# The closing normalisation of a two-block forward pass: the weights of the last norm applied during the last product, its common factor applied to four chunks at once, and the result stored in four transfers

## Chip, cores and metric

The kernel runs on one core of a Trainium2 chip. The metric is device time in microseconds (us), the median over executions of the whole kernel.

## What is computed

Two blocks of a language model run one after the other on 256 tokens of width 2048, in float32. The second block ends in a feed-forward part whose second product (width 5632 to 2048) is added to the residual `x`, and then the whole result is normalised. Cut to what matters here:

```python
def rmsnorm_2(x, g):
    x32 = x.astype(jnp.float32)
    y = x32 * lax.rsqrt(jnp.mean(x32 * x32, axis=-1, keepdims=True) + EPS)
    return (y * g.astype(jnp.float32)).astype(x.dtype)

# second_block, end
h = rmsnorm_2(x, norm_mlp[l])
x = x + conv_ffn(h, w_up[l], conv_w[l], conv_b[l], w_down[l])
return rmsnorm_2(x, norm_final)
```

Each output is the product of three numbers: `x`, a weight `g` that depends on the feature, and a factor that depends on the token and needs the sum of squares over all features of that token.

## The kernel before

**Layout.** Everything is kept transposed: features lie on the 128 partitions, tokens along the free dimension. `x` is 16 chunks (`NC_D`) of 128 features by 256 tokens (`S`). The norm's weight is then one number per partition and chunk (`pcol("norm_final_2", c)`), and the token's factor is one 128x256 tile, the same for every chunk (`rstd`, which is `tmp[3]`). `qy` is the output's buffer, 16 KB per partition; in memory the output has the same order, (128, 16, 256).

**Products.** Every weight is split into a high and a low float32r part. Weights stream in as *units* into `w_raw`, which has two slots. For each half of a unit ScalarE writes the high part (L1002), VectorE the low part (L1531), and TensorE multiplies: high part against both parts of the input (L542, 512 columns), low part against the high part of the input (L548, 256 columns). `hi_ready` and `lo_ready` release TensorE, `half_done` frees the slots of the split weights, `lo_ready` frees `w_raw` for SyncE's next load (L337).

**The last product** is FD1: 16 chunks of two units each, a unit being 11 blocks of 128x128 (halves of 6 and 5). At the end of a chunk VectorE adds the two halves of the accumulator to `x` (L2134, L2135, in `join_x`), which counts up `acc_free`; ScalarE then squares the chunk into `tmp` (L1425, in `square_x`), and GpSimd adds it to `sq_sum` (L418). ScalarE's order within a chunk is: the splits of two units, then the square of the chunk just finished.

**The tail.** TensorE sums the squares over the partitions by a product with ones (L635, and L637 for the last square), ScalarE takes the square root (L1049), VectorE the reciprocal (L1550). Then VectorE runs a loop of 8 passes with two instructions each that write the 16 chunks of `qy` (L2196), each counting `x_new` up by one, and SyncE stores `qy` whole (L396) and waits until it has landed. An instruction that needs the result of the one before it on the same engine waits for it by a semaphore (`Link`).

Of the kernel before, what the change touches and what calls it, by code (L numbers as in the profile page):

```python
# [21 lines left out]
ALU = mybir.AluOpType  # L22
ACT = mybir.ActivationFunctionType
AX = mybir.AxisListType

P = 128
S = 256
D = 2048
NC_D = D // P
# [77 lines left out]
def program(nc, dram):  # L107
    with ExitStack() as ctx:
# [107 lines left out]
        def sem(name):  # L216
            return ctx.enter_context(nc.semaphore(name))

        def pcol(name, c, width=1):
            return par[:, bass.ds(PARAM_COLS[name] + c, width)]  # L220
# [21 lines left out]
        x_new = sem("x_new")  # L242
# [73 lines left out]
        o2_ready = sem("o2_ready")  # L316
        o2_hi = sem("o2_hi")
        o2_free = sem("o2_free")
        out_stored = sem("out_stored")
        dve_link, act_link = sem("dve_link"), sem("act_link")  # L320

# [7 lines left out]
        @block.sync  # L329
        def _(sp):  # L330
            for k in range(4):
                sp.dma_start(x[:, 4 * k:4 * k + 4, :], dram["xt"][:, 4 * k:4 * k + 4, :]).then_inc(x_landed[k], 16)

            def load_unit(name, i, s, subs):

                sp.wait_ge(lo_ready, 2 * U0[name] + 2 + 4 * i + 2 * s)
                sp.dma_start(w_raw[:, s, 0:subs * P], dram["w_" + name][2 * i + s]).then_inc(w_landed[s], 16)  # L337

            def load(name, lo, hi, subs):
                with sp.Fori(lo, hi) as i:  # L340
                    for s in range(2):
                        load_unit(name, i, s, subs)

            def load_bias(buf, e, slot, head):

                base = bias_rows[head]
                for blk, (c0, n) in enumerate([(0, P), (P, S)]):
                    src = bass.AP(base.tensor, base.offset + (S - 1 - P * blk), [[511, P], [1, n]])
                    sp.dma_start(buf[:, slot, c0:c0 + n], src).then_inc(bias_landed[e], 16)

            bias_buf = [bias_a, bias_b]

            def load_biases(job0, head0, slots, t, e):
                sp.wait_ge(s2_read, job0 + 2 * t + e + 1)
                for g in range(slots):
                    load_bias(bias_buf[e], e, g, head0 + 4 * g + 2 * t + e)

            for name, n, subs in STREAM:
                if name == "O":
                    sp.wait_ge(o1_free, 1 + NC_D)  # L360
                    sp.dma_start(onehot[:], dram["onehot"]).then_inc(late_landed, 16)
                    sp.dma_start(table[0:32, :], dram["table"]).then_inc(late_landed, 16)
                if name == "A2":

                    sp.wait_ge(bias_stored, 512)
                    sp.wait_ge(std_ready, 5)
                    with sp.Fori(0, n // 2) as i:
                        for e in range(2):
                            load_unit(name, i, e, subs)
                            load_biases(JOB_C, 20, 1, i, e)  # L370
                elif name == "VAB":
                    load(name, 0, 2, subs)
                    for e in range(2):
                        load_biases(JOB_A, 0, 3, 0, e)
                    load(name, 2, n // 2, subs)
                elif name == "OC":

                    load(name, 0, 1, subs)
                    for e in range(2):
                        load_biases(JOB_A, 0, 3, 1, e)  # L380
                    load(name, 1, 5, subs)
                    for e in range(2):
                        load_biases(JOB_B, 12, 1, 0, e)
                    load(name, 5, n // 2, subs)
                elif name == "OA":
                    load(name, 0, 1, subs)
                    with sp.Fori(0, 3) as t:
                        for e in range(2):
                            for s in range(2):
                                load_unit(name, 2 * t + e + 1, s, subs)  # L390
                            load_biases(JOB_B, 12, 1, t + 1, e)
                    load(name, 7, 8, subs)
                else:
                    load(name, 0, n // 2, subs)
            sp.wait_ge(x_new, 48)
            sp.dma_start(dram["out"], qy[:]).then_inc(out_stored, 16)  # L396
            sp.wait_ge(out_stored, 16)


        @block.gpsimd  # L400
# [560 lines left out]
        def run_pairs(eng, name, trips, body, peel=False, link=None, per=0):  # L961

            lo = 0
            odd_end = next_subs(name) != subs_of[name]

            def one(i, n):
                if link:
                    link.begin(i, per)
                body(i, n)

            if peel:
                one(0, subs_of[name])
                lo = 1
            with eng.Fori(lo, trips - 1 if odd_end else trips) as i:
                one(i, subs_of[name])
            if odd_end:
                one(trips - 1, next_subs(name))
            if link:
                link.end(trips)
# [3 lines left out]
        def _(act):  # L983
# [436 lines left out]
            def square_x(name, c, s, gain=None):  # L1420
                act.wait_ge(ss_step, n_sq[0] + c + 1)
                act.wait_ge(acc_free, 2 + T0[name] + c + 1)
                if gain:
                    act.activation(f_hi[:, c, :], x[:, c, :], ACT.Identity, scale=pcol(gain, c)).then_inc(h_hi_ready, 1)
                act.activation(tmp[s][:, 0:S], x[:, c, :], ACT.Square).then_inc(sq_ready, 1)  # L1425
# [12 lines left out]
            for hx in range(2):  # L1438
                name = f"FU{hx}"

                def low_copy(i, s):
                    act.wait_ge(half_done, units_done(U0[name] + 2 * i + s))
                    act.wait_ge(acc_free, T0[name] + 2 * i + s + 1)
                    act.activation(low[:, s, :], PS[:, s, S:2 * S], ACT.Copy).then_inc(low_ready, 1)  # L1444

                def silu(i):
                    act.wait_ge(av_ready, n_v + i + 1)
                    act.activation(tmp[5][:, 0:S], tmp[4][:, 0:S], ACT.Silu).then_inc(silu_ready, 1)

                def hidden_hi(i):  # L1450
                    act.wait_ge(uv_ready, n_v + i + 1)
                    act.activation(u_hi[:, i, :], tmp[2][:, 0:S], ACT.Copy).then_inc(u_hi_ready, 1)

                def body(i, n):

                    first = isinstance(i, int) and i == 0
                    next_hi(U0[name] // 2 + i, 0, SUB)
                    if first and hx == 0:
                        deviation()
                        act.preload_act_table(ACT.Silu)  # L1460
                    if not first:
                        silu(i - 1)
                    low_copy(i, 0)
                    next_hi(U0[name] // 2 + i, 1, n)
                    if not first:
                        hidden_hi(i - 1)
                    low_copy(i, 1)
                run_pairs(act, name, FF2_H, body, peel=True)
                silu(FF2_H - 1)
                hidden_hi(FF2_H - 1)  # L1470
                n_v += FF2_H
                if hx == 0:
                    def body(i, n):
                        for s in range(2):
                            pair = U0["FD0"] // 2 + 2 * i + s
                            next_hi(pair, 0, DN2_SUB)
                            next_hi(pair, 1, n if s else DN2_SUB)
                    run_pairs(act, "FD0", 8, body)
                else:
                    act.preload_act_table(ACT.Sqrt)  # L1480

                    def body(i, n):
                        for s in range(2):
                            pair = U0["FD1"] // 2 + 2 * i + s
                            next_hi(pair, 0, DN2_SUB)
                            next_hi(pair, 1, n if s else DN2_SUB)
                            square_x("FD1", 2 * i + s, s)
                    run_pairs(act, "FD1", 8, body)
                    n_sq[0] += NC_D
            deviation()  # L1490
# [3 lines left out]
        def _(dve):  # L1494
# [695 lines left out]


            inverse_deviation()
            with dve.Fori(0, NC_D // 2) as i:
                for s in range(2):
                    c = 2 * i + s
                    stt(qy[:, c, :], x[:, c, :], pcol("norm_final_2", c), rstd, ALU.mult, ALU.mult).then_inc(x_new, 1)  # L2196


def shape_constants():
# [116 lines left out]
```

## Time and profile before

| | |
|---|---|
| median of 3 runs | 2939.89 us (2938.72 to 2939.92) |
| span of the profiled execution, first to last instruction | 2935.3 us |
| the median above that span | 4.6 us |
| TensorE matmul busy | 2812.5 us (96%) |
| VectorE busy | 1987.0 us (68%) |
| ScalarE busy | 1328.8 us (45%) |
| GpSimd busy | 125.9 us (4%) |
| granted TensorE clock, mean | 0.985 |

The profile gives times from the start of the span, which is the profiled execution's own time; what lies between it and the timed median is outside the program's instructions. Of the span the stretch from 2794 is the last product, the one from 2917 the tail.

### The profile page before, as it was taken

The numbers are of one execution on the slowest core, as the hardware profiler recorded it, in microseconds if no ns is written. First come the engines' busy times: TensorE is split into PE (matmuls) and PEld (weight loads), VectorE is DVE, ScalarE is ACT, GpSimd is POOL, SyncE is SP. The second block draws the span as 40 slices with busy tenths as digits, with TensorE's granted clock in tenths as the row PEclk, the third lists the DMA queues.
The fourth block names the chain that finished last, engine by engine and source line by source line (L and its number), as shares of the span: only waits on it lengthen the run. The fifth ranks groups of instructions, "written<-read, shape, count | busy, mean of one in ns | idle before, by whom it ended". The sixth has DMA issues, their size and how long they took to land.

```text
span 2935.3 us, 51422 instructions
## 1 busy us (share of the span) xinstructions
PE 2812.5 (96%) x16426; PEld 2438.6 (83%) x16426; DVE 1987.0 (68%) x3244; ACT 1328.8 (45%) x2139; POOL 125.9 (4%) x196
## 2 busy tenths in 40 slices
PE   5999899999998999999999899999889999999997
PEld 4887788888886888888888698788778888888886
DVE  6887767766757775457755645755578885688855
ACT  4554445554444444334443444444354444444443
POOL 0002000000010000000000000000010000000000
PEclk9999999999999999999999899999999999999999
DMA  4543444445553556656655344344355555555554
GB/s 151 179 167 141 159 160 156 156 158 184 187 191 115 186 186 217 216 195 209 207 200 188 143 159 167 106 152 130 112 161 190 186 180 184 194 187 187 186 172 154
DMA packets 87098, 503.29 MB, mean 171 GB/s; under 512 B 10213, under 2 KB 18693, under 8 KB 35803
## 3 DMA queue, kind: packets, MB, share of 16 engines
q1 hardware_dynamic: 83468, 491.05, 47.9%
q0 software_dynamic: 2992, 10.86, 1.3%
q8 instruction: 36, 0.59, 0.1%
q10 hardware_dynamic: 576, 0.58, 0.1%
q14 instruction: 26, 0.21, 0.0%
HBM read 500.29 MB, written 10.55 MB: 174 GB/s over the span
## 4 chain that ended last, share of the span: by engine, by line
PE 78%; DVE 9%; issue 6%; ACT 4%; DMA 1%; DVEq 1%; ACTq 1%; SPq 0%
PE PS L542 45%; PE PS L548 23%; ACT w L1002 2%; DVE w L1531 2%; DVE tmp L1542 2%; PE PS L622 1%; PE PS L623 1%; PE PS L624 1%; PE PS L559 1%; PE PS L801 1%; PE PS L793 1%; DMA w_raw<-in_w_OB 1%; PE PS L561 1%; PE PS L560 1%; DVE tmp L1887 0%
## 5 line engine op out<-in xcount | busy, mean ns | idle before, releaser
L1531 DVE TENSOR_TENSOR w<-w_raw,w 128x1024 fp32r<-128x1024 f32 (+3 forms) x1020 | 1105.1, 1120 | 423.5 <-ACT w L1002 421.1
L1002 ACT ACTIVATE w<-w_raw 128x1024 fp32r<-128x1024 f32 (+3 forms) x1020 | 945.6, 965 | 382.1 <-PE PS L548 210.9
L542 PE MATMUL PS<-h,w 128*128 128x512 f32 x3104 | 813.4, 403 | 33.8 <-ACT w L1002 14.7
L542 PEld LDWEIGHTS PS<-h,w 128*128 128x128 f32 x3104 | 564.5, 191 | 171.6 <-issue 30.2
L548 PEld LDWEIGHTS PS<-h,w 128*128 128x128 f32 x3104 | 426.6, 192 | 31.4
L542 PE MATMUL PS<-u,w 128*128 128x512 f32 x1728 | 440.8, 393 | 5.2 <-ACT w L1002 5.2
L548 PE MATMUL PS<-h,w 128*128 128x256 f32 x3104 | 435.4, 283 | 0.0
L542 PEld LDWEIGHTS PS<-u,w 128*128 128x128 f32 x1728 | 308.2, 189 | 58.3 <-ACT w L1002 5.8
L542 PE MATMUL PS<-f,w 128*128 128x512 f32 x1408 | 353.1, 392 | 2.8 <-issue 2.8
L542 PEld LDWEIGHTS PS<-f,w 128*128 128x128 f32 x1408 | 253.3, 189 | 48.7 <-issue 2.9
L548 PEld LDWEIGHTS PS<-u,w 128*128 128x128 f32 x1728 | 241.0, 190 | 21.0
L548 PE MATMUL PS<-u,w 128*128 128x256 f32 x1728 | 247.1, 282 | 0.0
L548 PEld LDWEIGHTS PS<-f,w 128*128 128x128 f32 x1408 | 192.1, 190 | 13.7
L548 PE MATMUL PS<-f,w 128*128 128x256 f32 x1408 | 196.3, 282 | 0.0
L1444 ACT ACTIVATE low<-PS 128x256 f32<-128x256 f32 x88 | 33.9, 385 | 211.6 <-PE PS L548 211.6
L542 PE MATMUL PS<-d,w 128*128 128x512 f32 x512 | 128.5, 393 | 0.6 <-ACT w L1002 0.6
L1234 ACT ACTIVATE u<-tmp 128x256 f32 (+1 forms) x64 | 26.7, 418 | 215.5 <-DVE tmp L1887 215.5
L1542 DVE TENSOR_REDUCE tmp<-PS 128x256 f32<-128x512 f32 x131 | 89.8, 686 | 35.4 <-PE PS L548 33.2
L542 PEld LDWEIGHTS PS<-d,w 128*128 128x128 f32 x512 | 92.0, 189 | 17.6 <-issue 0.9
L622 PE MATMUL PS<-w,h 128*128 128x256 f32 x256 | 74.9, 293 | 5.4 <-DVE tmp L1542 5.4
L623 PE MATMUL PS<-w,h 128*128 128x256 f32 x256 | 74.1, 289 | 0.0
L548 PEld LDWEIGHTS PS<-d,w 128*128 128x128 f32 x512 | 69.8, 190 | 5.0
(271 smaller groups left out, 2533.7 us busy)
## 6 DMA issues: line engine op xcount, KB each, us to landing
w_raw<-in_w_FU SPq DMA_DIRECT2D x88, 1024.0 KB, 4.7
w_raw<-in_w_UP SPq DMA_DIRECT2D x64, 1024.0 KB, 4.8
w_raw<-in_w_DN SPq DMA_DIRECT2D x64, 1024.0 KB, 4.8
w_raw<-in_w_FD SPq DMA_DIRECT2D x64, 704.0 KB, 4.1
w_raw<-in_w_G SPq DMA_DIRECT2D x32, 1024.0 KB, 4.8
w_raw<-in_w_Q SPq DMA_DIRECT2D x18, 1024.0 KB, 4.8
w_raw<-in_w_X SPq DMA_DIRECT2D x16, 1024.0 KB, 4.7
w_raw<-in_w_Y SPq DMA_DIRECT2D x16, 1024.0 KB, 4.8
```

The lines of the kernel that those rows point to most:

```text
L542: pe.matmul(PS[:, bank, :], w_hi[:, 2 * s + hf, k * P:(k + 1) * P], rhs[:, k0 + k].rearrange("p a b -> p (a b)"), start=start and k == 0, ...
L548: mm = pe.matmul(PS[:, bank, S:2 * S], w_lo[:, 2 * s + hf, k * P:(k + 1) * P], rhs[:, k0 + k, 0, :], start=False, stop=stop and k == n - 1)
L559: pe.matmul(acc, w0, r[:, 0, :], start=start and k == 0, stop=False)
L560: pe.matmul(acc, w0, r[:, 1, :], start=False, stop=False)
L561: mm = pe.matmul(acc, w1, r[:, 0, :], start=False, stop=last)
L622: pe.matmul(acc, a0, w0, start=c == 0, stop=False)
L623: pe.matmul(acc, a0, w1, start=False, stop=False)
L624: mm = pe.matmul(acc, a1, w0, start=False, stop=c == NC_D - 1)
L1002: act.activation(w_hi[:, 2 * s + hf, 0:n * P], w_raw[:, s, off * P:(off + n) * P], ACT.Copy)\
L1444: act.activation(low[:, s, :], PS[:, s, S:2 * S], ACT.Copy).then_inc(low_ready, 1)
L1531: tt(w_lo[:, slot, 0:n * P], w_raw[:, s, off * P:(off + n) * P], w_hi[:, slot, 0:n * P].bitcast(F32), ALU.subtract).then_inc(lo_ready, 1)
L1542: return dve.tensor_reduce(out, PS[:, s, :].rearrange("p (a b) -> p b a", a=2), AX.X, ALU.add)
```

## The change

The 16 instructions on VectorE that multiplied `x` by weight and factor together are taken apart. ScalarE multiplies each chunk by the norm's weights into `qy`, right behind the chunk's square, during FD1; it counts a new semaphore, `out_scaled`. After the reciprocal VectorE multiplies four chunks at a time by the factor (read again for each chunk), and SyncE stores each group of four chunks by a transfer of its own.

```diff
@@ SyncE
-            sp.wait_ge(x_new, 48)
-            sp.dma_start(dram["out"], qy[:]).then_inc(out_stored, 16)
-            sp.wait_ge(out_stored, 16)
+            for g in range(4):
+                own = slice(4 * g, 4 * g + 4)
+                sp.wait_ge(x_new, 32 + 4 * g + 4)
+                sp.dma_start(dram["out"][:, own, :], qy[:, own, :]).then_inc(out_stored, 16)
+            sp.wait_ge(out_stored, 64)
@@ ScalarE, the body of FD1
                             square_x("FD1", 2 * i + s, s)
+                            act.activation(qy[:, 2 * i + s, :], x[:, 2 * i + s, :], ACT.Identity,
+                                           scale=pcol("norm_final_2", 2 * i + s)).then_inc(out_scaled, 1)
@@ VectorE, the tail
             inverse_deviation()
-            with dve.Fori(0, NC_D // 2) as i:
-                for s in range(2):
-                    c = 2 * i + s
-                    stt(qy[:, c, :], x[:, c, :], pcol("norm_final_2", c), rstd, ALU.mult, ALU.mult).then_inc(x_new, 1)
+            dve.wait_ge(out_scaled, NC_D)
+            for g in range(4):
+                own = slice(4 * g, 4 * g + 4)
+                tt(qy[:, own, :], qy[:, own, :], windows(tmp[3], 0, P, 0, [[0, 4], [1, S]]), ALU.mult).then_inc(x_new, 4)
```

In the order of instructions it shows in two places. The first is ScalarE at the end of the program, the last two chunks of FD1 and the tail; `w_50` is the split weight, `tmp_96` and `tmp_97` hold the squares. Before:

```order
L1002 ACTIVATE w_50<-w_raw 128x768
L1002 ACTIVATE w_50<-w_raw 128x640
L1425 ACTIVATE tmp_96<-x 128x256
L1002 ACTIVATE w_50<-w_raw 128x768
L1002 ACTIVATE w_50<-w_raw 128x640
L1425 ACTIVATE tmp_97<-x 128x256
L1049 ACTIVATE tmp_98<-PS,eps 128x256
```

And of the change, from the same place on:

```order
L1005 ACTIVATE w_50<-w_raw 128x768
L1005 ACTIVATE w_50<-w_raw 128x640
L1428 ACTIVATE tmp_96<-x 128x256
L1491 ACTIVATE qy<-x,par 128x256
L1005 ACTIVATE w_50<-w_raw 128x768
L1005 ACTIVATE w_50<-w_raw 128x640
L1428 ACTIVATE tmp_97<-x 128x256
L1491 ACTIVATE qy<-x,par 128x256
L1052 ACTIVATE tmp_98<-PS,eps 128x256
```

Each chunk has one instruction more, between its square and the next unit's split; the last of them stands between the last square and the square root.

The second place is the end of VectorE's program, from the last chunk's two additions on (`tmp_99` is the factor). Before, a loop that runs 8 times:

```order
L2134 TENSOR_TENSOR x<-PS,x 128x256
L2135 TENSOR_TENSOR x<-PS,x 128x256
L1550 RECIPROCAL tmp_99<-tmp_98 128x256
L2193 UNCONDITIONAL_BRANCH
L2193 ISA
L2196 ISA
L2196 SCALAR_TENSOR_TENSOR qy<-x,par,tmp_99 128x256
L2196 ISA x2
L2196 SCALAR_TENSOR_TENSOR qy<-x,par,tmp_99 128x256
L2193 REGISTER_ALU
L2193 COMPARE_AND_BRANCH
```

And of the change:

```order
L1536 TENSOR_TENSOR w_50<-w_raw,w_50 128x640
L2139 TENSOR_TENSOR x<-PS,x 128x256
L2140 TENSOR_TENSOR x<-PS,x 128x256
L1555 RECIPROCAL tmp_99<-tmp_98 128x256
L2201 TENSOR_TENSOR qy<-qy,tmp_99 128x1024 x4
L108 UNCONDITIONAL_BRANCH
```

The loop with its register and branch instructions is gone, and four instructions of 1024 columns stand in a row behind the reciprocal.

## Rows read from the trace of the kernel before

**Rows 1.** The profile's page: span, busy time, and the chain that ended last.
```profile
span 2935.3 us, 51422 instructions
...
PE 78%; DVE 9%; issue 6%; ACT 4%; DMA 1%; DVEq 1%; ACTq 1%; SPq 0%
```

**Rows 2.** Busy time by stretch: us, then each engine's busy us.
```profile
2794.00:2917.00 123.00, 120.45 (x689) 105.44 (x688) 65.93 (x94) 53.14 (x80) 10.75 (x15) 1.00 0.51 170
...
2928.60:2935.30 6.70, 0.00 (x0) 0.00 (x0) 0.00 (x0) 0.00 (x0) 0.00 (x0) 0.50 0.74 313
```

**Rows 3.** Waits in the last product: us in total, times, longest.
```profile
ACT tmp L1425 <- DVE x L2135: 52.8, 15, 4.2
...
PE PS L542 <- ACT w L1002: 2.5, 1, 2.5
```

**Rows 4.** Timeline of one chunk's end in FD1: start, us, engine, instructions.
```profile
2872.22 0.42 ACT L1425 ACTIVATE tmp<-x 128x256 f32 x1 [4.22 <-DVE x L2135]
...
2872.65 1.48 ACT L1002 ACTIVATE w<-w_raw 128x768 fp32r<-128x768 f32 x2
...
2874.61 1.24 PEld L542 LDWEIGHTS PS<-u,w 128*128 128x128 f32 x6
```

**Rows 5.** Timeline of the first chunk's end in FD1.
```profile
2803.49 1.48 ACT L1002 ACTIVATE w<-w_raw 128x768 fp32r<-128x768 f32 x2 [0.24 <-DMA w_raw<-in_w_FD]
...
2805.25 0.78 PEld L542 LDWEIGHTS PS<-u,w 128*128 128x128 f32 x4
```

**Rows 6.** ScalarE's groups by shape in the OB product, and FD1's table load.
```profile
L1424 ACT ACTIVATE f<-x,par x12 | 6.0, 498 | 1.3 <-DVE x L2135 1.3
L1425 ACT ACTIVATE tmp<-x 128x256 f32 x12 | 4.8, 402 | 0.0
...
L1480 ACT ACT_TABLE_LOAD x1 | 1.3, 1283 | 0.0
```

**Rows 7.** Timeline of the tail.
```profile
2918.29 0.42 ACT L1425 ACTIVATE tmp<-x 128x256 f32<-128x256 f32 x1 [5.93 <-DVE x L2135]
2918.76 0.70 PE L637 MATMUL PS<-tmp,ones 128*128 128x256 f32 x2 [1.05 <-ACT tmp L1425]
2919.49 0.47 ACT L1049 ACTIVATE tmp<-PS,eps 128x256 f32<-128x256 f32 x1 [0.79 <-PE PS L637]
2920.00 1.75 DVE L1550 RECIPROCAL tmp<-tmp 128x256 f32<-128x256 f32 x1 [1.81 <-ACT tmp L1049]
2922.12 6.44 DVE L2196 SCALAR_TENSOR_TENSOR qy<-x,par,tmp 128x256 f32 x16 [0.37 <-DVE tmp L1550]
2928.59 0.35 SPq L396 DMA_DIRECT2D out<-qy  x1
```

**Rows 8.** VectorE's timeline in FU1: two 1024-column instructions back to back.
```profile
2744.26 2.35 DVE L1531 TENSOR_TENSOR w<-w_raw,w 128x1024 fp32r<-128x1024 f32 x2
2746.53 0.42 DVE L2154 TENSOR_TENSOR u<-tmp,u 128x256 f32 x1
```

**Rows 9.** DMA issues: KB each, median us from issue to landing.
```profile
w_raw<-in_w_FD SPq DMA_DIRECT2D x64, 704.0 KB, 4.1
...
w_raw<-in_w_OC SPq DMA_DIRECT2D x16, 384.0 KB, 3.1
...
out<-qy SPq DMA_DIRECT2D x1, 2048.0 KB, 6.3
...
bias_line<-rows POOLq DMA_DIRECT2D x3, 8.0 KB, 1.7
```

**Rows 10.** Stretches of the final store: us, engines, clock, DMA share, GB/s.
```profile
2930.00:2931.00 1.00, 0.00 (x0) 0.00 (x0) 0.00 (x0) 0.00 (x0) 0.00 (x0) 0.50 1.26 524
...
2929.25:2934.00 4.75, 0.00 (x0) 0.00 (x0) 0.00 (x0) 0.00 (x0) 0.00 (x0) 0.50 1.04 442
```

**Rows 11.** Timeline of SyncE, the end of one stretch of loads in FD1.
```profile
2882.95 0.33 SPq L337 DMA_DIRECT2D w_raw<-in_w_FD  x1
2884.80 0.34 SPq L337 DMA_DIRECT2D w_raw<-in_w_FD  x1
```

More of the change, by code:

```diff
@@ L318, in program @@
         o2_free = sem("o2_free")
+        out_scaled = sem("out_scaled")
         out_stored = sem("out_stored")
```

## The prediction

> **What bounds the kernel now.** I read the page first: TensorE makes up 78% of the chain that ended last, and the whole span is 2935.3 us [rows 1]. So the kernel as a whole is bound by its products, and a change that leaves them alone can only win in a place where TensorE has nothing to do. The busy time by stretch shows where that is [rows 2]. In the last product, 2794 to 2917, TensorE is busy 120.45 of 123 us, ScalarE only 53. From 2917 on TensorE has almost nothing to do, and in the last 6.7 us no engine works at all: the output is being stored. The timeline of the tail [rows 7] has what lies between: sums, root and reciprocal, and then VectorE alone in its loop. The change adds work to the first stretch and takes from the loop and the store, 13.5 us together. In numbers: the reciprocal ends at 2921.75, the loop's first instruction starts at 2922.12 and the last ends at 2928.56, the store is issued at 2928.59 and lands 6.3 us later [rows 9], at 2934.9. The span ends 0.4 us behind the landing.
>
> **The added work on ScalarE.** Sixteen instructions are added, one behind each chunk's square. The nearest row is the same operation in the OB product, a 128x256 multiplication by a column of `par`: 498 ns, and beside it the square takes 402 [rows 6]. Next to a square it adds 0.40 to 0.50 us to ScalarE's line. What is queued behind it is the split of the next unit. In the chunk shown, the square ends at 2872.64 and the split starts at 2872.65, so the split moves by the full amount. The two halves take 1.48 us, the first (6 of 11 blocks) about 0.81, so it is ready at 2873.46; TensorE loads it at 2874.61 [rows 4]. That is 1.15 us of slack, and 0.65 to 0.75 is left. The low part is wanted later still, since TensorE first goes through the six blocks of the high part, each 512 columns wide. The tightest chunk is the first of FD1: split from 2803.49, ready at 2804.30, wanted at 2805.25, slack 0.95 us [rows 5]. The split there was waiting 0.24 us for its load, which eats part of the delay. The delay cannot add up from chunk to chunk, since ScalarE stands idle before every square, 52.8 us over 15 of them [rows 3]; and TensorE waits for a split once in this product, 2.5 us, where in the other chunks it does not wait at all. The loads of `w_raw` follow VectorE's split and are issued up to 0.5 us later; they take 4.1 us (median) and a slot is loaded once per chunk of 7.7 us (123 us by 16), so a load that takes 4.1 and two splits of about 0.8 on either engine leave it a microsecond or two. So I take 0 for the product. The cover is TensorE's own time on the unit before; without it each chunk would cost 0.4 to 0.5 us, 8 us in all, which is the outer bound of this term; it belongs to the third rival.
>
> **The last of the sixteen** stands between the last square and the square root. The square ends at 2918.71, the multiplication by 2919.2; the sum over partitions that the root waits for ends at 2919.46 [rows 7]. It is hidden with 0.25 us to spare. The new wait of VectorE on `out_scaled` is then met 2.5 us before the reciprocal ends; behind it are only the four products, and nothing waits.
>
> **The four products.** Before, VectorE needed 2928.56 - 2921.75 = 6.81 us: 0.37 for the loop's entry and 6.44 for sixteen instructions, 0.40 each. Now it needs four of 1024 columns. The nearest row is a product-like instruction of the same width: two in a row take 2.35 us, and the next starts 2.27 us after the first, so 1.13 us each and 0.09 for the last one's end [rows 8]. Four: 4.61 us. The reciprocal's result must be waited for: the 0.37 before the loop is the upper bound, with the branch and register instructions of the loop's entry in it, and 0.03, the step from the end of the loop to the store's issue, is the lower; I take 0.1, since no branch is left. So the four end at 2923.07, 2924.20, 2925.33 and 2926.46. The last word is written 2.1 us earlier, and the first quarter is ready at 2923.07, 5.5 us before anything could be stored until now.
>
> **The four stores.** A trace row for a 512 KB store does not exist, so I bound it. The one store of 2048 KB is issued at 2928.59, its data run from 2929.25 to 2934.0, and it lands at 2934.9 [rows 9, 10]: 0.66 us ahead of the data, 4.75 us of data at 442 GB/s, 0.9 behind them. A quarter is 1.19 us of data. VectorE delivers one each 1.13 us, so the DMA engines run without a gap from the first issue on (2923.12): data from 2923.78, four times 1.19 without a pause, 2928.54, landing at 2929.44. From the last issue, 2926.51, it is 2.9 us to there; the smallest store on the page takes 1.7 us [rows 9], and 1.7 plus 1.19 gives the same. The upper bound is by loads: 384 KB in 3.1 and 704 KB in 4.1 us give 3.5 for 512 KB, hence 2930.0; and if the four run at the 328 GB/s that these two rows have between them (320 KB in 1.0 us), data take 6.4 us and land at 2931.1. The lower bound is the fastest stretch of the store, 524 GB/s [rows 10], 1.0 us per quarter: then VectorE's pace sets it, and the last quarter lands at 2926.51 + 0.66 + 1.0 + 0.9 = 2929.07. I take 2929.6, near the store's own rate, because that is the only row that writes `qy` to memory, with a little for four starts. SyncE's issue takes 0.35 us each, well under 1.13.
>
> **The sum.** Landing at 2929.6 for 2934.9: 5.3 us less, of which 2.1 are VectorE's and 3.2 are the storing that now lies beside it. Of the span, 2935.3 becomes 2930.0; the median of the runs shown stands 4.6 us above the span, and that does not change. 2939.9 - 5.3 = 2934.6 us, or 0.18%. A change of 0.2%, 5.9 us, is about what a measurement of this kernel can tell from none, so the forecast lies just inside it.
>
> The Trainium skill has a rule that speaks against such a split: its page "DMA: Bandwidth & Descriptors", section "Measured (HBM→SBUF, 128 partitions, SWDGE, issued from GpSimd)", says to batch transfers to at least 1 MiB for three quarters of the peak rate. Its figure for one transfer (section "Anatomy of one DMA — SWDGE (gpsimd) path") is 2.0 us and the bytes at 436 GB/s, by which, as an estimate, one store is 6.8 us and a quarter 3.2; four that did not overlap would be 12.8. By that, issued from 2923.12, they would land at 2935.9, a microsecond later than the one store does now. The trace has 6.3 us where that figure gives 6.8, and it shows no split store; what a split does here is the second rival below.
>
> **Rivals.**
> - *Everything at its better end.* The last quarter lands at 2929.1, VectorE's start comes 0.05 earlier, and the saving is 5.9 us or more: 2933.7, faster by over 0.2%. For it speaks that the store ran for a whole microsecond at 524 GB/s; against it the mean of 442 [rows 10]. It is decided by the spread of the runs too, 1.2 us over three. 0.30.
> - *The stores do not overlap, or drain far below the one store's rate.* If each waited for the landing before it, four times 2.85 from 2923.12 end at 2934.5: 2939.5, no change. Against it: two loads are issued 1.85 us apart on this queue with 4.1 us to landing each [rows 9, 11], so the queue holds several. At 328 GB/s the saving is 3.8 us, 2936.1. 0.10 together, all within 0.2%.
> - *The added work hits TensorE.* It happens if ScalarE's line grows by more than 0.95 to 1.15 us per chunk. The plain instruction is half of that. But if the multiplication and the square wanted different tables, each chunk would load two, 1.283 us each [rows 6]: 3.0 us more, 1.85 beyond the slack, in 15 chunks 28 us: 2963, slower. Against it: in the OB product the two functions alternate 16 times and the rows show no table load between. 0.04.
> - The forecast itself, 2934.0 to 2936: 0.56.
>
> **The numbers.** The likeliest case gives 2934.6. The better case lies 1 us below with the runs' spread around it, the slow stores up to 2936.1 and 2939.5. The range 2932.9 to 2936.9 leaves out the table loads, stores in series, and half of the outer fringe on each side. Faster by over 0.2%: 0.33 (the better case and a part of the forecast's edge); slower: 0.04; within: 0.63.
>
> **What the profile of the changed kernel would show.** Right: no new wait of TensorE in FD1 and a product that ends at 2917 as before; the root at 2919.5; four products from about 2921.85, 1.13 apart; four stores 1.13 apart, the first at 2923.1; the span at 2930.0. Wrong, by step: a TensorE wait on L1005 after a square, the split's slack misread; a root later than 2919.5, the last multiplication uncovered; products slower than 1.13, the factor read again costs something; a last store that takes over 3.5 us from issue to landing, the stores' rate.

## The result, and the profile after

| | before | changed |
|---|---|---|
| median of 20 runs each | 2937.78 us (2935.22 to 2941.39) | 2933.58 us (2929.53 to 2935.84) |
| ratio, 95% interval | | 0.9982 (0.9976 to 0.9989) |
| span of the profiled execution | 2935.3 us | 2932.0 us |
| start of the reciprocal to the end of the span | 15.3 us | 10.0 us |

The kernel became faster by 0.18%, and the interval leaves 1 out. The forecast was 2934.6 us, a saving of 5.3 us or 0.18%. The medians above differ by 4.2 us and the ratio stands for 5.3 (0.0018 of 2938), with 3.2 to 7.1 as its interval; both are noisy measures of a few microseconds. The last line of the table is the sharp one, since everything that the change takes away lies in that stretch, and one profile gives it to a tenth: 15.3 - 10.0 = 5.3 us. The 4.6 us that the tables of before put between the span and the median are not all outside the program's instructions. Every execution on record has 1.7 to 1.9 us there (2932.0 and 2933.8 in the changed kernel's profile); the other 2.8 us are the profiled execution of before, which was shorter than the median of the three timed ones.

The timeline of the tail of the changed kernel (start, us, engine, line and operation, count, idle time before it) answers to [rows 7]:

```profile
2920.27 0.42 ACT L1428 ACTIVATE tmp<-x 128x256 f32<-128x256 f32 x1 [5.53 <-DVE x L2140]
2920.59 0.49 ACT L1491 ACTIVATE qy<-x,par 128x256 f32<-128x256 f32 x1
...
2920.73 0.70 PE L640 MATMUL PS<-tmp,ones 128*128 128x256 f32 x2 [1.05 <-ACT tmp L1428]
2921.47 0.47 ACT L1052 ACTIVATE tmp<-PS,eps 128x256 f32<-128x256 f32 x1 [0.39 <-PE PS L640]
2921.98 1.75 DVE L1555 RECIPROCAL tmp<-tmp 128x256 f32<-128x256 f32 x1 [1.81 <-ACT tmp L1052]
2923.82 4.63 DVE L2201 TENSOR_TENSOR qy<-qy,tmp 128x1024 f32<-128x1024 f32 x4
2925.07 3.74 SPq L399 DMA_DIRECT2D out<-qy  x4
```

Read it from top to bottom against the forecast. The last multiplication on ScalarE ends at 2921.08, the sum over partitions at 2921.43, and the root starts at 2921.47, 0.04 behind the sum, just as before (2919.46 and 2919.49): the added instruction is hidden. From the reciprocal's end (2923.73) to the first product are 0.09 us, where the loop's entry had taken 0.37. The four products take 4.63 us in place of 4.61 expected. The first store goes out at 2925.07, 3.09 us behind the reciprocal's start (3.12 expected). In shorter stretches the timeline of SyncE shows the four issues one by one, 1.13 to 1.14 us apart:

```profile
2925.07 0.35 SPq L399 DMA_DIRECT2D out<-qy  x1
2926.21 0.35 SPq L399 DMA_DIRECT2D out<-qy  x1
2927.35 0.33 SPq L399 DMA_DIRECT2D out<-qy  x1
2928.48 0.33 SPq L399 DMA_DIRECT2D out<-qy  x1
```

What the stores then do is in two views. The DMA issues (KB each, median us from issue to landing) answer to [rows 9]; the stretches (length, five engines, granted clock, DMA share, GB/s) to [rows 10]:

```profile
out<-qy SPq DMA_DIRECT2D x4, 512.0 KB, 2.9
```

```profile
2925.75:2926.00 0.25, 0.00 (x0) 0.00 (x0) 0.25 (x1) 0.00 (x0) 0.00 (x0) 0.50 0.41 164
2926.00:2927.00 1.00, 0.00 (x0) 0.00 (x0) 1.00 (x2) 0.00 (x0) 0.00 (x0) 0.50 1.00 401
...
2929.00:2930.00 1.00, 0.00 (x0) 0.00 (x0) 0.00 (x0) 0.00 (x0) 0.00 (x0) 0.50 1.03 406
2930.00:2931.00 1.00, 0.00 (x0) 0.00 (x0) 0.00 (x0) 0.00 (x0) 0.00 (x0) 0.50 1.01 406
```

From 2926 to 2931 the DMA engines are full at 401 to 414 GB/s: once the first store has begun, they never run dry, and the last packet ends at 2931.26, 2.8 us after the last issue. So it is the data that set the end from there on, not VectorE: a quarter, 512 KB or 524,288 bytes, takes 1.29 us at 406 GB/s, and VectorE delivers one each 1.13.

In the last product nothing new is waited for. These are TensorE's waits in the changed kernel, with the length of each in all, how often, and the longest, and they answer to [rows 3]:

```profile
PEld PS L545 <- ACT w L1005: 2.8, 1, 2.8
PE PS L545 <- ACT w L1005: 2.5, 1, 2.5
```

Still the reciprocal of this profile starts 2.0 us later than in the kernel before (2921.98 and 2920.00), which is why the two spans differ by 3.3 and not by 5.3. Of that, 0.64 us had come about before FD1 began (2798.17 for 2797.53), and 1.34 in FD1's first unit, ahead of the first added instruction at 2805.13. The stretches of that place show what happened, first in the changed kernel and then in the one before (the columns are those above; the clock is the third number from the right):

```profile
2797.00:2799.00 2.00, 0.83 (x2) 0.74 (x3) 0.85 (x1) 1.99 (x4) 0.00 (x0) 0.69 0.00 0
2799.00:2801.00 2.00, 2.00 (x6) 1.52 (x6) 2.00 (x4) 1.11 (x2) 0.00 (x0) 0.50 0.04 8
```

```profile
2797.00:2799.00 2.00, 1.47 (x6) 1.23 (x7) 1.49 (x2) 2.00 (x4) 0.00 (x0) 1.00 0.00 0
2799.00:2801.00 2.00, 2.00 (x13) 1.74 (x13) 1.81 (x3) 0.47 (x1) 0.00 (x0) 1.00 0.30 76
```

In both, TensorE stood idle for 2.55 us just before. In the changed kernel's execution it was then granted half its clock, the 1.2 GHz of its two levels, and got through 6 products in 2 us instead of 13. Four of the twelve profiles of this document have such a stretch here: the changed kernel, groups_22444, groups_16x1 and scale_x4. All four have the added work on ScalarE; of the eight profiles without such a stretch five have it too, and the stretch lies ahead of the first added instruction. That the change does not bring it about is likely from this and not shown; the runs with the added work alone (scale_only below) took no longer than before.

### The profile page after: what moved, and what is told of

Read it like the earlier page. It is cut to its first block, busy times and chain, and to the rows that moved or that the text cites. A ratio compares the mean times of both kernels' runs of the same rounds, so it can differ in the third digit from the quotient of the medians.

```text
span 2932.0 us, 51395 instructions
## 1 busy us (share of the span) xinstructions
PE 2812.9 (96%) x16426; PEld 2439.0 (83%) x16426; DVE 1985.4 (68%) x3232; ACT 1334.1 (46%) x2155; POOL 125.9 (4%) x196
## 4 chain that ended last, share of the span: by engine, by line
PE 78%; DVE 9%; issue 6%; ACT 4%; DMA 1%; DVEq 1%; ACTq 1%; SPq 0%
PE PS L545 45%; PE PS L551 23%; ACT w L1005 2%; DVE w L1536 2%; DVE tmp L1547 2%; PE PS L625 1%; PE PS L626 1%; PE PS L627 1%; PE PS L562 1%; PE PS L804 1%; PE PS L796 1%; DMA w_raw<-in_w_OB 1%; PE PS L564 1%; PE PS L563 1%; DVE tmp L1892 0%
## 5 line engine op out<-in xcount | busy, mean ns | idle before, releaser
L551 PEld LDWEIGHTS PS<-f,w 128*128 128x128 f32 x1408 | 192.1, 190 | 13.7
```

The lines of the kernel that those rows point to most:

```text
L551: mm = pe.matmul(PS[:, bank, S:2 * S], w_lo[:, 2 * s + hf, k * P:(k + 1) * P], rhs[:, k0 + k, 0, :], start=False, stop=stop and k == n - 1)
```

## Experiments

Each was compared with the kernel before on the same chip. Since the whole effect is 5 us and runs of one kernel spread over 6, the main reading is the stretch from the start of the reciprocal to the end of the span, and for the last product the stretch from its first product behind the 2.55 us wait to the sum over partitions. The table collects them; the texts follow.

| kernel | products by | stores | from the reciprocal on | ratio to before (95%) |
|---|---|---|---|---|
| before | loop of 16 | 1 | 15.3 us | 1 |
| changed | 4 wide | 4 | 10.0 us | 0.9982 (0.9976 to 0.9989) |
| one_store | 4 wide | 1 | 13.2 us | 0.9989 (0.9980 to 0.9998) |
| stores_only | loop of 16 | 4 | 11.6 us | 0.9992 (0.9983 to 1.0001) |
| straight_16 | 16 without loop | 4 | 11.2 us | 0.9983 (0.9974 to 0.9992) |
| stores_late | 4 wide | 4, all after the fourth wide product | 13.4 us | 0.9995 (0.9986 to 1.0004) |
| groups_22444 | 5 | 5 | 9.9 us | 0.9981 (0.9972 to 0.9990) |
| groups_8x2 | 8 | 8 | 9.8 us | 0.9983 (0.9974 to 0.9992) |
| groups_16x1 | 16 | 16 | 11.7 us | 0.9992 (0.9982 to 1.0001) |
| scale_only | loop of 16 | 1 | 15.3 us | 1.0001 (0.9992 to 1.0010) |
| scale_x2 | 4 wide | 4 | 10.0 us | 0.9981 (0.9972 to 0.9990) |
| scale_x4 | 4 wide | 4 | 10.0 us | 1.0005 (0.9996 to 1.0014) |

**The wide products alone.** In the changed kernel, the four stores are undone:

```diff
-            for g in range(4):
-                own = slice(4 * g, 4 * g + 4)
-                sp.wait_ge(x_new, 32 + 4 * g + 4)
-                sp.dma_start(dram["out"][:, own, :], qy[:, own, :]).then_inc(out_stored, 16)
-            sp.wait_ge(out_stored, 64)
+            sp.wait_ge(x_new, 48)
+            sp.dma_start(dram["out"], qy[:]).then_inc(out_stored, 16)
+            sp.wait_ge(out_stored, 16)
```

> The change with its four products kept and one store of 2048 KB after them, as before. Theory (two savings, VectorE's 2.1 us and 3.2 us of storing laid beside it): from the reciprocal's start to the span's end 13.2 us (before 15.3, with the whole change 10.0); median 2.1 us under before, ratio 0.9993. Rival (all of the saving is VectorE's): 10 us and 0.9982.

The timeline of its tail:

```profile
2920.51 1.75 DVE L1553 RECIPROCAL tmp<-tmp 128x256 f32<-128x256 f32 x1 [1.80 <-ACT tmp L1050]
2922.36 4.63 DVE L2199 TENSOR_TENSOR qy<-qy,tmp 128x1024 f32<-128x1024 f32 x4
2927.02 0.35 SPq L397 DMA_DIRECT2D out<-qy  x1
```

The store goes out 6.5 us behind the reciprocal's start instead of 8.6 and lands after 6.3 as before; the span ends at 2933.7. 13.2 us, as the theory had it: VectorE's part is 2.1 us.

**The four stores alone.** The kernel before with the change's SyncE part only (the diff above, the other way round).

> The kernel before with its loop of sixteen instructions, but four stores, each once its four chunks are counted. Nothing is added to the last product. Theory: the last store is issued where the one was, 8.6 us behind the reciprocal's start, and lands after 2.9 instead of 6.3 us, so the stretch is 11.9 us; ratio 0.9988. Rival (the stores gain nothing of their own): 15.3 us and 1.000.

```profile
2922.01 1.75 DVE L1552 RECIPROCAL tmp<-tmp 128x256 f32<-128x256 f32 x1 [1.81 <-ACT tmp L1051]
2924.13 6.44 DVE L2198 SCALAR_TENSOR_TENSOR qy<-x,par,tmp 128x256 f32 x16 [0.37 <-DVE tmp L1552]
2925.84 5.08 SPq L398 DMA_DIRECT2D out<-qy  x4
```

The span ends at 2933.6, 11.6 us behind the reciprocal's start, 0.3 better than expected, since a store that has the engines to itself (one every 1.6 us) lands after 2.6 and not after 2.9. So the stores alone save 3.7 us and the products alone 2.1; together that would be 5.8, and the change has 5.3. The missing 0.5 is the queueing seen above: with the faster products the quarters come quicker than they can be stored, and the last one lands 3.1 us behind its issue and not 2.6.

**The split without the overlap.** In the changed kernel every store waits for all products:

```diff
-                sp.wait_ge(x_new, 32 + 4 * g + 4)
+                sp.wait_ge(x_new, 48)
```

> The change, but all four stores wait until all four products are done, so that splitting the store is alone and nothing lies beside VectorE. Theory (stores on one queue overlap; the smaller pieces cost a little rate, 406 instead of 442 GB/s): the last store lands 6.7 to 7.0 us behind the first issue, and the stretch from the reciprocal's start to the span's end is 13.7 us. Rival (each store pays its 2.9 us): 11.6 us of storing, stretch 18.4.

```profile
2921.06 1.75 DVE L1555 RECIPROCAL tmp<-tmp 128x256 f32<-128x256 f32 x1 [1.81 <-ACT tmp L1052]
2927.56 2.89 SPq L399 DMA_DIRECT2D out<-qy  x4
```

The last issue starts at 2929.3, the median landing is 4.0 us after its issue, and the span ends at 2934.5: 13.4 us, against 13.2 with one store (expected 13.7). Cutting one transfer of 2048 KB into four costs 0.2 us. It is the overlap that pays, and the cut is nearly free. The trace also shows what the 0.2 us are. These are the stretches from the first data packet to the end of the last, of the one store of before, of these four, and of the eight stores of the run groups_8x2 below:

```profile
2929.43:2934.52 5.09, 0.00 (x0) 0.00 (x0) 0.00 (x0) 0.00 (x0) 0.00 (x0) 0.50 0.97 412
```

```profile
2928.41:2933.75 5.34, 0.00 (x0) 0.00 (x0) 0.00 (x0) 0.00 (x0) 0.00 (x0) 0.50 0.99 393
```

```profile
2925.89:2931.53 5.64, 0.00 (x0) 0.00 (x0) 3.34 (x6) 0.00 (x0) 0.00 (x0) 0.50 1.00 372
```

The DMA engines are full in all three (0.97 to 1.00), but the packets are of 16, 4 and 2 KB, a packet being one partition's row of the transfer, and the smaller ones go by at 393 and 372 GB/s where the large ones had 412.

**Is ScalarE's share needed?** The kernel before, its loop written out in Python, and four stores:

```diff
-            with dve.Fori(0, NC_D // 2) as i:
+            for i in range(NC_D // 2):
```

> The kernel before with its sixteen instructions written out without the loop, and four stores; nothing is added on ScalarE, no wide products. It asks what ScalarE's share of the change is worth. Theory A (the loop's branches and registers, not the width, set the pace): about 0.34 us each, as sixteen narrow products took in the run with sixteen stores, 5.5 us in all and a stretch of 10.9 us. Theory B (an instruction with two multiplications needs its 0.40 in any case): 6.4 us and 11.6, as with the loop.

```profile
2921.31 1.75 DVE L1552 RECIPROCAL tmp<-tmp 128x256 f32<-128x256 f32 x1 [1.81 <-ACT tmp L1051]
2923.09 6.42 DVE L2198 SCALAR_TENSOR_TENSOR qy<-x,par,tmp 128x256 f32<-128x256 f32 x16
2924.80 5.08 SPq L398 DMA_DIRECT2D out<-qy  x4
```

Sixteen instructions in straight code take 6.42 us, in the loop 6.44: theory B holds, the loop cost only its entry (0.03 us of gap here, 0.37 before). The stretch is 11.2 us, 0.4 below what theory B had, as the entry is gone. So 4.1 of the 5.3 us can be had without touching the last product; taking the weights out of the tail brings the other 1.2.

**Finer groups.** The groups of products and stores are changed together, here for the run with 2, 2, 4, 4, 4 chunks; the others have eight of two and sixteen of one.

```diff
+            groups = [(0, 2), (2, 4), (4, 8), (8, 12), (12, 16)]
+            for at, (lo, hi) in enumerate(groups):
+                sp.wait_ge(x_new, 32 + hi)
+                sp.dma_start(dram["out"][:, lo:hi, :], qy[:, lo:hi, :]).then_inc(out_stored, 16)
+            sp.wait_ge(out_stored, 16 * len(groups))
...
+            for lo, hi in [(0, 2), (2, 4), (4, 8), (8, 12), (12, 16)]:
+                tt(qy[:, lo:hi, :], qy[:, lo:hi, :], windows(tmp[3], 0, P, 0, [[0, hi - lo], [1, S]]), ALU.mult).then_inc(x_new, hi - lo)
```

> The change with groups of 2, 2, 4, 4 and 4 chunks for products and stores. Theory (the data engines bind, so the first issue sets the end): the first store is issued 0.55 us sooner, the second takes its 0.68 us of data, and the stretch is 9.7 us instead of 10.0. Rival (VectorE's last product sets the end): no gain, 10.0 or 0.1 more for one instruction more.

> Eight products and eight stores of two chunks. Theory (the data engines bind): first issue 0.55 us sooner, 8 times 0.66 us of data without a gap, stretch 9.5 us. Rival (VectorE binds): eight products cost 0.2 us more than four, but the last store is only 256 KB, so 9.6 to 9.8.

> Sixteen products and sixteen stores of one chunk, 128 KB each. Theory: the first issue is 0.8 us sooner, but each issue takes SyncE 0.35 to 0.5 us, so the sixteenth comes 16 times 0.45 = 7.2 us behind the product's start and the stretch is 11 us. Rival (issues are not the limit, the data are): 9.5 us.

The tails of the runs with eight and with sixteen:

```profile
2922.48 1.75 DVE L1555 RECIPROCAL tmp<-tmp 128x256 f32<-128x256 f32 x1 [1.80 <-ACT tmp L1052]
2924.32 4.90 DVE L2200 TENSOR_TENSOR qy<-qy,tmp 128x512 f32<-128x512 f32 x8
2925.04 4.54 SPq L399 DMA_DIRECT2D out<-qy  x8
```

```profile
2921.15 1.75 DVE L1555 RECIPROCAL tmp<-tmp 128x256 f32<-128x256 f32 x1 [1.80 <-ACT tmp L1052]
2922.94 5.46 DVE L2200 TENSOR_TENSOR qy<-qy,tmp 128x256 f32<-128x256 f32 x16
2923.39 7.73 SPq L399 DMA_DIRECT2D out<-qy  x16
```

With 2, 2, 4, 4, 4 the stretch is 9.9 us (9.7 expected), with eight 9.8 (9.5 expected, 9.6 to 9.8 by its rival). The first issue does come 0.53 us sooner, but only 0.1 to 0.2 of that is left at the end. For eight the stretch shown above tells where the rest went: the DMA engines never run dry (share 1.00), so the data bind, as the theory had it, but with packets of 2 KB they take 5.64 us, 0.30 more than the 5.34 of four stores. The rival had the right number for a wrong reason. With 2, 2, 4, 4, 4 the data take 5.75 us at a share of 0.92, so there the engines did stand idle for a part of it, and the starts that come sooner are mostly lost to that. With sixteen, SyncE is the limit as expected: 7.73 us for sixteen issues, one each 0.49, while VectorE is done 2.3 us before the last of them starts. 11.7 us, worse than with four stores by 1.7. None of these can be told from the change in the timed runs.

**The added work alone.** ScalarE's part of the change is kept, its result overwritten by the loop of before, and there is one store, as before (that part of the edit is not shown):

```diff
             dve.wait_ge(out_scaled, NC_D)
-            for g in range(4):
-                own = slice(4 * g, 4 * g + 4)
-                tt(qy[:, own, :], qy[:, own, :], windows(tmp[3], 0, P, 0, [[0, 4], [1, S]]), ALU.mult).then_inc(x_new, 4)
+            with dve.Fori(0, NC_D // 2) as i:
+                for s in range(2):
+                    c = 2 * i + s
+                    stt(qy[:, c, :], x[:, c, :], pcol("norm_final_2", c), rstd, ALU.mult, ALU.mult).then_inc(x_new, 1)
```

> ScalarE multiplies each chunk by the norm's weights during the last product, as in the change, and VectorE then overwrites it with the loop of before; one store. So only the added work is there. Theory (it is hidden): the last product has no new wait of TensorE, the tail is 15.3 us, ratio 1.000. Rival (it hits TensorE or the square root): product longer by up to 8 us, ratio up to 1.0027.

The first product behind the wait and the sum over partitions, of this run and of the kernel before:

```profile
2797.98 1.66 PE L543 MATMUL PS<-u,w 128*128 128x512 f32 x6 [2.55 <-ACT w L1003]
2917.53 0.60 PE L636 MATMUL PS<-sq_sum,ones 128*128 128x256 f32 x2
```

```profile
2797.53 1.67 PE L542 MATMUL PS<-u,w 128*128 128x512 f32 x6 [2.55 <-ACT w L1002]
2917.11 0.60 PE L635 MATMUL PS<-sq_sum,ones 128*128 128x256 f32 x2
```

That is 119.55 us for the last product with the added work and 119.58 without; in the run with one store, which has the same added work, it is 119.57. Zero, as costed. The time is that of before too, 1.0001. So the 1.34 us that the changed kernel's profile lost in this product are the half-clock stretch: the same added work without it costs nothing.

**How much cover there is.** The change with one or three more multiplications per chunk into buffers that nobody reads; with three it is

```diff
+                            for dest in (xr, h_hi, h_lo):
+                                act.activation(dest[:, 2 * i + s, :], x[:, 2 * i + s, :], ACT.Identity,
+                                               scale=pcol("norm_final_2", 2 * i + s))
                             act.activation(qy[:, 2 * i + s, :], x[:, 2 * i + s, :], ACT.Identity,
                                            scale=pcol("norm_final_2", 2 * i + s)).then_inc(out_scaled, 1)
```

> The change with one further multiplication per chunk on ScalarE, into a buffer that nobody reads: 0.8 us per chunk, inside the slack of 1.15 us. Theory: no new wait of TensorE in the last product, the last square root 0.1 to 0.3 us later, since two multiplications end at about the sum over partitions or just behind it; stretch from the reciprocal on 10.0 us as with the change. Rival (the slack is smaller than read): waits of 0.1 us and more in each chunk, as the run with four has them.

> The change with three further multiplications per chunk, into buffers that nobody reads, ahead of the one into qy. Theory (a slack of about 1.15 us per chunk, of which one takes 0.40): four take 1.6 us, so TensorE waits about 0.45 us in each of 15 chunks, 7 us in all, and the last square root comes 1.1 us later; time 2.5 to 4 us over before, ratio 1.001. Rival (the slack is larger, since the split waits for other things): no waits of TensorE, product as before, only the square root 1.1 us later, ratio 0.9986.

TensorE's waits with three more, from FD1's first unit on:

```profile
PEld PS L545 <- ACT w L1005: 8.2, 16, 2.8
```

and one chunk of it:

```profile
2905.22 0.49 ACT L1494 ACTIVATE qy<-x,par  x1
...
2905.62 1.46 ACT L1005 ACTIVATE w<-w_raw 128x768 fp32r<-128x768 f32 x2
...
2906.50 1.22 PEld L545 LDWEIGHTS PS<-u,w 128*128 128x128 f32 x6 [0.32 <-ACT w L1005]
```

With one more, the same row is

```profile
PEld PS L545 <- ACT w L1005: 3.1, 2, 2.8
```

which is one new wait of 0.3 us, where none was expected, and the last product takes 119.98 us, 0.4 more than before. The wait is in a chunk in which the split had first stood 0.70 us for its load. The root still follows the sum at 0.04 us, so it is not 0.1 to 0.3 late.

With three more there are 16 waits, 5.4 us more than the one of before: 14 of about 0.32 and one of 0.99, again where the split had waited for its load (0.57 us). The last product takes 127.4 us, with one half-clock stretch in it. That stretch cost 1.5 us here (the first unit took 5.49 us and not 3.98), and without it the product is 125.9, which is 6.3 longer than before (7 expected) or 0.42 for each of 15 chunks. The root came 0.8 us late (1.1 expected). So two multiplications of 0.40 are covered in 14 of 15 chunks and four in none: the slack lies between 0.8 and 1.6 us, and 1.6 less the 0.42 that TensorE lost gives 1.2, where I had read 1.15 from one chunk.

## Why the prediction was right, and where it was wrong

**The sum** was right as a whole: 5.3 us forecast, 5.3 in the profile from the reciprocal on, 0.18% both ways.

**The step that failed** is not in the mechanism but in the last step, from the sum to what kind of result it would be (within 0.2%: 0.63; faster by over 0.2%: 0.33): "A change of 0.2%, 5.9 us, is about what a measurement of this kernel can tell from none, so the forecast lies just inside it." That took a share of the time, 0.2%, for what a measurement can resolve. With 20 runs on either side the interval is 0.07% to each side, a third of it, and 5.3 us are clearly more than nothing. A forecast of 0.18% faster should have been given out as faster, not as the same with one chance in three of more. The spread of three runs, 1.2 us, had hinted at that, though the twenty then spread over 6.2; it is their number that makes the interval narrow. As to the 0.2% line itself, the measured ratio lies inside it, and the interval, 0.9976 to 0.9989, on both sides of it.

**The added work on ScalarE: right.** Read off one chunk as 0.40 to 0.50 us within 1.15 us of slack, it costs 0.40 of ScalarE's time in a slack of about 1.2, and nothing in the product.

**The last of the sixteen: right,** 0.35 us to spare for 0.25 predicted, because it follows the square at 0.32 instead of 0.42 us.

**The four products: right,** 4.63 for 4.61, start 0.09 for 0.1. The row of the same width carried over to an instruction that reads one operand over again for each chunk.

**The four stores: right in sum, wrong in parts that cancelled.** From the first issue to the landing I had 6.5 us (2923.12 to 2929.6), and the changed kernel has 6.5 (2925.07 to 2931.6, the span's end less 0.4). That the parts cancelled so well is luck. I had 0.66 us ahead of the data, 4.75 of data and 0.9 behind them, and the same stretch in the changed kernel, first packet to the end of the last, is

```profile
2925.92:2931.26 5.34, 0.00 (x0) 0.00 (x0) 2.53 (x3) 0.00 (x0) 0.00 (x0) 0.50 0.98 393
```

so 0.85 ahead, 5.34 of data and 0.3 to 0.4 behind. The mis-sized term is the data: a quarter takes 1.33 us and not 1.19 (the 1.29 above leaves out the start and the end). Two things are in that. The smaller packets cost 0.25 us (5.34 for 5.09), and the rest is how I read [rows 10], 442 GB/s over 4.75 us. The view counts a packet where it starts. This stretch of the kernel before shows that it can't be read as a rate over short stretches, for no engine can be busy 2.3 times over:

```profile
2933.75:2934.00 0.25, 0.00 (x0) 0.00 (x0) 0.00 (x0) 0.00 (x0) 0.00 (x0) 0.50 2.30 983
```

The packets of 16 KB take 0.62 us each, so those that start just before 2934.0 end at 2934.52: the one store's data took 5.09 us at 412 GB/s, as shown above, and the "0.9 behind the data" were partly data. The 524 GB/s of the better case was the same artefact, and that case with it; its own sum, by the way, gives 2934.0 (5.9 less than 2939.9) and not 2933.7.

**The rivals.** Stores in series are refuted: the data of the four follow each other without a gap (share 0.98), where stores in series would have paid the time ahead of and behind the data four times, and four at once (stores_late) end 0.2 us later than one. The Trainium skill's page "DMA: Bandwidth & Descriptors", section "Measured (HBM→SBUF, 128 partitions, SWDGE, issued from GpSimd)", gives as a rule to batch transfers to at least 1 MiB for three quarters of the peak rate. Its figures are of loads issued from GpSimd; here stores issued from SyncE, of half that size, ran at 393 GB/s where the one of 2048 KB had 412, lost 0.2 us when they were issued together, and won 3.2 by starting earlier (13.2 to 10.0). Even eight of 256 KB lost nothing against four. The added work hitting TensorE is refuted for one multiplication and shown for four, with two at the edge. A table load between square and multiplication does not occur: ScalarE has 16 table loads in the whole program before and 16 after, and in the tail the root follows both with no row between.

## What to carry to other kernels

When a kernel ends in compute, then store, with nothing else running, cut both into a few pieces and let them overlap: four pieces took 15.3 us to 10.0, more than half of it by the stores alone, and pieces so small that SyncE's issue (one each 0.49 us, where 128 KB of data need about 0.4) outlasts their data give it back. A factor that is known early can be moved under a product that has slack, but look at the slack for the instruction queued behind it, in microseconds per repetition and in the tightest one, where a late load may already use some of it; here it was about 1.2 us for a cost of 0.4. And weigh a forecast against the noise of the planned number of runs, not against a fixed share.

## What the runs showed of the hardware beyond that

- A VectorE instruction with two multiplications and 256 columns goes by at 0.40 us with or without a loop (6.44 and 6.42 us for 16); one with a single multiplication at 0.34 (5.46 for 16), and at 1.13 to 1.16 per 1024 columns.
- Sixteen issues of 128 KB stand 0.49 us apart on SyncE (0.45 us each), where four of 512 KB that come 1.13 us apart occupy it 0.33 to 0.35 us each. Four of 512 KB issued with no wait between (stores_late) occupy it 0.35 to 1.19 us each.
- With the DMA engines full, the data of one store of 2048 KB (packets of 16 KB) go to memory at 412 GB/s, four of 512 KB (4 KB) at 393 and eight of 256 KB (2 KB) at 372.
- After the same 2.55 us of idle time ahead of FD1, TensorE ran on at 2.4 GHz in eight of the twelve profiles and at 1.2 GHz in four, at a cost of 1.3 to 1.5 us. Over the 20 runs of the changed kernel the mean granted clock goes from 0.984 to 0.987 of full speed: five runs had 0.987, four of them took 2929.5 to 2931.7 us and one 2934.1, and the two with 0.984 took 2934.8 and 2935.1. That part of the spread of 6 us comes from the clock is likely, but was not tested by itself.
